# A hybrid decoder layer on eight cores: the last two blocks of normed rows stay in SBUF from the first to the second stage, and each stage's first two weights are loaded in the stage before it

**Profiler page.** One profiled execution on the slowest core, in us unless ns is written; L12 is line 12 of the kernel. 1 busy time (PEld: TensorE's weight loads), 2 busy tenths in 40 slices (PEclk: granted clock), 3 DMA queues, 4 the chain that ended last, 5 costly groups with the idle time before them and its releaser, 6 DMA issues. The chain is left out here.

```text
span 1010.1 us, 15646 instructions; the slowest of 8 cores (900.0 to 1010.1 us)
## 1 busy us (share of the span) xinstructions
PE 850.2 (84%) x5672; PEld 708.3 (70%) x5672; DVE 620.4 (61%) x1047; ACT 439.0 (43%) x909; POOL 376.8 (37%) x457
## 2 busy tenths in 40 slices
PE   0579888998897888784799999999948599999993
PEld 0468888986886776562587978787726488888882
DVE  0587698977998949632344545444635659676642
ACT  2575634566533555352332323333234547464540
POOL 1464535452537442221023322232310128646452
PEclk9999999999997897587699999999968799999997
DMA  3625769667874442201744030100019457755401
GB/s 118 220 66 116 148 150 149 170 143 173 133 179 98 131 114 61 65 11 61 267 138 126 1 126 2 49 1 1 2 39 369 128 185 240 226 164 199 142 21 43
DMA packets 114845, 120.68 MB, mean 119 GB/s; under 512 B 31783, under 2 KB 97831, under 8 KB 114745
## 3 DMA queue, kind: packets, MB, share of 16 engines
q1 hardware_dynamic: 114745, 119.44, 42.9%
HBM read 93.33 MB, written 26.08 MB: 118 GB/s over the span
## 5 line engine op out<-in xcount | busy, mean ns | idle before, releaser
L1415 PE MATMUL bg_ring<-bg_u,bg_kept 128*128 128x388 f32 (+6 forms) x728 | 124.6, 326 | 7.3 <-POOL bg_kept L878 4.6
L1415 PEld LDWEIGHTS bg_ring<-bg_u,bg_kept 128*128 128x128 f32 (+1 forms) x728 | 106.9, 191 | 16.6 <-issue 10.1
L1415 PE MATMUL bg_ring<-bg_u,bg_left 128*128 128x388 f32 (+2 forms) x600 | 103.1, 330 | 6.8 <-ACT bg_stage L945 3.3
L1828 POOL TENSOR_TENSOR bs_a_row<-bs_a_row,bs_c_row 128x768 f32<-128x768 f32 (+2 forms) x40 | 56.7, 1418 | 134.6 <-DVE bs_c_row L1922 134.6
L1415 PEld LDWEIGHTS bg_ring<-bg_u,bg_left 128*128 128x128 f32 x600 | 97.3, 196 | 8.8 <-ACT bg_stage L945 3.8
L1163 DVE SCALAR_TENSOR_TENSOR bg_out<-bg_stage,bg_conv_w,bg_out 128x384 f32<-128x384 f32 (+2 forms) x120 | 92.0, 769 | 13.4 <-ACT bg_stage L945 9.5
L2005 PE MATMUL bs_acc<-bs_w_hi,bs_u 128*128 128x512 f32 x224 | 76.8, 415 | 16.2 <-DMA bs_u<-bu_d 13.0
L2005 PE MATMUL bs_acc<-bs_u,bs_w_hi 128*128 128x384 f32 (+1 forms) x320 | 77.3, 327 | 0.0
L2714 PE MATMUL bf_b_up<-bf_up_hi,bf_u_hi 128*128 128x512 f32 x176 | 69.5, 395 | 1.5 <-DVE bf_u_lo L2659 1.5
L2714 PE MATMUL bf_b_up<-bf_up_lo,bf_u_hi 128*128 128x512 f32 x176 | 69.2, 393 | 0.0
L2714 PE MATMUL bf_b_up<-bf_up_hi,bf_u_lo 128*128 128x512 f32 x176 | 69.0, 392 | 0.0
(11 more groups left out here) (272 smaller groups left out, 1897.4 us busy)
## 6 DMA issues: line engine op xcount, KB each, us to landing
bf_w_raw<-w_units SPq DMA_DIRECT2D x44, 512.0 KB, 4.7
bf_w_raw<-w_rows SPq DMA_DIRECT2D x30, 512.0 KB, 5.1
bu_d<-bg_u SPq DMA_DIRECT2D x26, 512.0 KB, 7.1
bs_u<-bu_d SPq DMA_DIRECT2D x6, 1536.0 KB, 11.4
bg_region<-bproj SPq DMA_DIRECT2D x26, 256.0 KB, 4.0
bg_x_in_t<-w_in SPq DMA_DIRECT2D x12, 512.0 KB, 5.1
bg_x_in_t<-h SPq DMA_DIRECT2D x10, 512.0 KB, 4.8
bproj<-bg_out SPq DMA_DIRECT2D x24, 192.0 KB, 3.2
```

Source lines behind the costliest of these rows:

```text
L1415: last = nc.tensor.matmul(to, weights(tile, wt)[:, k, 0:m], u[:, p, b % 2, k, cols], start=(j == 0), stop=(j == len(parts) - 1))
L1828: nc.gpsimd.tensor_tensor(a_row[:, r, :, 0:w], a_row[:, r, :, 0:w], c_row[:, r, :, 1:w + 1], ALU.mult)\
```

**Timings so far.**

| what | value |
|---|---|
| time, median of 3 runs | 1013.65 us (1009.9 to 1015.55) |
| the profiled execution | 1012.16 us, span of its slowest core (core 2) 1010.1 us |
| core 0 and core 4 (arm e) | 900.0 and 907.1 us |
| core 1 (arm d) | 998.7 us |
| core 5 (arm c) | 991.8 us |
| core 2 (arm b) | 1010.1 us, mean granted clock 0.919 |
| cores 3, 6, 7 (arm a) | 948.6, 950.0, 966.1 us |
| busy on core 2: PE, DVE, ACT, POOL | 850.2 (84%), 620.4 (61%), 439.0 (43%), 376.8 us (37%) |
| DMA on core 2 | 120.68 MB, mean 119 GB/s |

**Computes.**

```python
u = rmsnorm(h, attn_pre_norm)
q_g, k_g, v_g, a_g, b_g, z_g, q_s, k_s, v_s = split(u @ w_in)      # 1024 x 3592
y_g = gated_deltanet(q_g, k_g, v_g, a_g, b_g, z_g, ...)            # 4 heads of 128, short causal conv, chunks of 64, gated norm
y_s = stick_breaking(q_s, k_s, v_s, sb_norm_w)                     # 8 heads of 64
h = h + rmsnorm(concat([y_g, y_s]) @ w_out, attn_post_norm)
# stick_breaking: A[t, s] = sigmoid(z_ts) * prod_{s<j<t} (1 - sigmoid(z_tj)), s < t; y = rmsnorm(A @ v)
x = rmsnorm(h, ffn_pre_norm)
f = causal_dwconv(x @ w_ffn_up) + conv_b                           # 1024 x 5632, 3 taps
gate, up = split(f)
h = h + rmsnorm((gelu(gate) * up) @ w_ffn_down, ffn_post_norm)     # 2816 x 1024
```

**Change tried.** The two blocks of rows that the first stage handles last are no longer stored and reloaded: `u` is one tile that lives over both stages, and the second stage reads its first two key blocks where the first stage left them. The first two key blocks therefore must be the last two blocks of the first stage, which they were not on arm b, so arm b's key blocks go from 3, 3, 3, 3 and 2 tiles to 3, 2, 3, 3 and 3 tiles. A tile `raw` of two weights lives over all three stages; the first stage loads the second stage's first two weights into it once its own weights are split, and the second stage loads the third's in the same way. At the start of the third stage the two weights are cast and split ahead of `y`, where before a half of `y` and a weight took turns. The hunks on the third stage are shown for arms a and b (`out_and_ffn_rows`); those of the other arms are alike.

```diff
@@ -62,7 +63,7 @@
     Arm("d", [366], False, [(0, 3), (3, 6), (6, 9)], [(0, 3), (3, 6), (6, 9)], [(6, 9), (3, 6), (0, 3)]),
     Arm("c", [286], False, [(0, 3), (3, 6), (6, 9), (9, 12)], [(0, 3), (3, 8), (8, 12)], [(9, 12), (6, 9), (3, 6), (0, 3)]),
     Arm("b", [254], True, [(0, 3), (3, 6), (6, 9), (9, 11), (11, 14)], [(0, 3), (3, 8), (8, 11), (11, 14)],
-        [(11, 14), (8, 11), (5, 8), (2, 5), (0, 2)]),
+        [(11, 14), (9, 11), (6, 9), (3, 6), (0, 3)]),
     Arm("a", [126, 126, 126], True, [(0, 3), (3, 6), (6, 9), (9, 11), (11, 14), (14, 17)], [(0, 3), (3, 9), (9, 14), (14, 17)],
...
@@ -322,7 +322,7 @@
         add(("ZO",), ("P", NBK - 1, NL - 1, last_share))
         add(("QN1",), ("SILQ", GH - 1))
         add(("QN2",), ("QN1",))
-        for t in range(NT):
+        for t in range(BLOCKS[NBK - 2][0]):
             for part in range(2):
                 add(("SPILL", t, part), ("X2", t, 1))
 
@@ -462,9 +462,8 @@
     with ExitStack() as ctx:
         m_ = Pool(nc, ctx, arm.tag + "g")
         kept = m_.sb("kept", [P, KEPT, 2, KT, P], F32R)
-        u = m_.sb("u", [P, 2, 2, KT, HX + 3 * P], F32R)
         region = m_.sb("region", [P, 4, KT, P])
-        x_in_t = m_.sb("x_in_t", [P, 2, D])
+        x_in_t = raw
         junk_x = m_.sb("junk_x", [P, D], mybir.dt.bfloat16)
         w_row = m_.sb("w_row", [P, D])
...
@@ -786,12 +785,16 @@
                         sp.wait_ge(zero_ok, 3)
                         for b in range(NBLK):
                             sp.dma_start(corner(b, u_o, n), tt_d[c, :, b].rearrange("h i j -> i h j")).then_inc(uo_in[n], 16)
+            sp.wait_ge(wl_ok, NL + NS)
+            for n in range(2):
+                sp.dma_start(raw[:, n], w_sb[n]).then_inc(next_in, 16)
             sp.wait_ge(out_ok, sum(len(out_lanes(s)) for s in OUT_STEPS))
             sp.dma_start(y_t[0:GH].rearrange("t p k -> p t k"), z[:, :, QW - W:]).then_inc(y_stored, 16)
             sp.wait_ge(qs_stored, 16 * sum(kind == "sb_q" for kind, _ in SHORT_TILES))
-            for b in range(2):
-                sp.wait_ge(spilled[b], spilled_by(NBK + (NBK + b) % 2))
+            for b in range(min(2, NBK - 2)):
+                sp.wait_ge(spilled[b], spilled_by(NBK - 2 + (NBK - 2 - b) % 2))
             sp.wait_ge(y_stored, 16)
+            sp.wait_ge(next_in, 32)
 
...
@@ -1638,6 +1641,11 @@
     TILES_IN = KEY_COLS // P
     LAST_Q = Q_TILES - 1
     W_UNITS = 8
+    assert list(KEY_BLOCKS[0:2]) == [arm.blocks[-1], arm.blocks[-2]]
+
+    def slot(b):
+
+        return (len(arm.blocks) - 1 - b) % 2
 
     def tiles_of(b):
         return list(range(*KEY_BLOCKS[b]))
@@ -1718,8 +1726,7 @@
 
     with ExitStack() as ctx:
         m_ = Pool(nc, ctx, arm.tag + "s")
-        u = m_.sb("u", [P, 2, 2, KT, KEY_COLS], F32R)
-        w_raw = m_.sb("w_raw", [P, 2, D])
+        w_raw = raw
...
         @block.sync
         def _(sp):
             def load_w(n):
-                if n >= 2:
-                    sp.wait_ge(wl_ok, n - 1)
+                sp.wait_ge(wl_ok, n - 1)
                 sp.dma_start(w_raw[:, n % 2], w_sb[n]).then_inc(w_in[n % 2], 16)
 
-            def load_u(b, half=None):
+            def load_u(b):
                 c0, w = start_of(b), width(b)
-                ks, sem = (slice(0, KT), u_in[b % 2]) if half is None else (slice(half * 4, half * 4 + 4), u_first[half])
                 for part in range(2):
-                    sp.dma_start(u[:, b % 2, part, ks, 0:w].bitcast(F32), u_d[part, :, ks, c0:c0 + w]).then_inc(sem, 16)
-
-            load_w(0)
-            load_u(0, 0)
-            load_w(1)
-            load_u(0, 1)
+                    sp.dma_start(u[:, part, slot(b), :, HX:HX + w].bitcast(F32), u_d[part, :, :, c0:c0 + w]).then_inc(u_in[b % 2], 16)
+
             for n in range(2, 4):
                 load_w(n)
             sp.dma_start(q_raw[:], proj_q[8:12].rearrange("t p k -> p t k")).then_inc(q_in, 16)
@@ -1784,18 +1785,21 @@
                 sp.dma_start(tile[:], dram).then_inc(const_in, 16)
             for n in range(4, W_UNITS):
                 load_w(n)
-            load_u(1)
             for b in range(2, NBLK):
                 sp.wait_ge(proj_ok, proj_at["k", b - 2, PAIRS - 1] + 1)
                 load_u(b)
+            sp.wait_ge(wl_ok, W_UNITS)
+            for n in range(2):
+                sp.dma_start(raw[:, n], w_next[n]).then_inc(next_in, 16)
             for p in range(PAIRS):
                 sp.wait_ge(y_ok, p + 1)
                 sp.dma_start(y_t[GH + p], y[:, p, QW - W:]).then_inc(stored, 16)
             sp.wait_ge(stored, 16 * PAIRS)
+            sp.wait_ge(next_in, 32)
 
         def u_loaded(b):
 
-            return 32 * (b // 2 + b % 2)
+            return 32 * (b // 2)
 
         @block.gpsimd
...
@@ -1841,7 +1845,8 @@
 
             def hi(n):
                 if n < W_UNITS:
-                    act.wait_ge(w_in[n % 2], 16 * (n // 2 + 1))
+                    if n >= 2:
+                        act.wait_ge(w_in[n % 2], 16 * (n // 2))
                     nc.scalar.copy(w_hi[:, n], w_raw[:, n % 2]).then_inc(wh_ok, 1)
 
             def take(i):
@@ -1977,28 +1982,26 @@
         def _(pe):
             def project(i):
                 kind, b, n = PROJ[i]
-                s, a = b % 2, acc[i % 2]
+                s, a = slot(b), acc[i % 2]
                 if i >= 2:
                     pe.wait_ge(taken_ok, i - 1)
                     if PROJ[i - 2][0] == "k":
                         pe.wait_ge(klo_ok, K_PROJ.index(PROJ[i - 2]) + 1)
-                if n == 0 and kind == "v":
-                    pe.wait_ge(*((u_in[s], u_loaded(b)) if b else (u_first[0], 32)))
+                if n == 0 and kind == "v" and b >= 2:
+                    pe.wait_ge(u_in[b % 2], u_loaded(b))
                 if kind == "k" and b == 0:
                     pe.wait_ge(wl_ok, 4 + n + 1)
                 for k in range(KT):
                     if i == 0:
                         if k % 2 == 0:
                             pe.wait_ge(wl_ok, k // 2 + 1)
-                        if k == KT // 2:
-                            pe.wait_ge(u_first[1], 32)
                     if kind == "v":
-                        unit, c0 = k // 2, off(b, tiles_of(b)[n])
+                        unit, c0 = k // 2, HX + off(b, tiles_of(b)[n])
                         right = [w[:, unit].rearrange("p (k c) -> p k c", k=2)[:, k % 2] for w in (w_hi, w_lo)]
-                        left = [u[:, s, part, k, c0:c0 + P] for part in range(2)]
+                        left = [u[:, part, s, k, c0:c0 + P] for part in range(2)]
                         to = a[:]
                     else:
-                        right = [u[:, s, part, k, 0:width(b)] for part in range(2)]
+                        right = [u[:, part, s, k, HX:HX + width(b)] for part in range(2)]
                         left = [w[:, 4 + n, k * P:(k + 1) * P] for w in (w_hi, w_lo)]
                         to = a[:, 0:width(b)]
...
+def out_and_ffn_rows(nc, arm, y_t, h0, w_units, w_rows, post_v, pre_v, ident_d, conv_w_d, conv_b_d, ffn_v, out_r, stored, raw):
 
 
 
@@ -2394,7 +2402,7 @@
     UB, TB = (3, 3) if R == 1 else (2, 2)
     with ExitStack() as ctx:
         m_ = Pool(nc, ctx, arm.tag + "f")
-        w_raw = m_.sb("w_raw", [P, RAW, D])
+        w_more = m_.sb("w_more", [P, RAW - 2, D])
...
@@ -2441,6 +2449,9 @@
         ON_POOL = [n for n, (kind, i) in enumerate(UNITS) if (kind == "up" and i % 4 == 3 and i > 3) or (kind == "row" and i >= KT and i % 2)]
         ON_DVE = [n for n in range(NU) if n not in ON_POOL]
 
+        def w_raw(n):
+            return raw[:, n % RAW] if n % RAW < 2 else w_more[:, n % RAW - 2]
+
         def low_done(n):
 
             return (lo_pool, ON_POOL.index(n) + 1) if n in ON_POOL else (lo_dve, ON_DVE.index(n) + 1)
@@ -2467,11 +2478,10 @@
                 if n >= RAW:
                     sp.wait_ge(*low_done(n - RAW))
                 src = w_rows[i] if kind == "row" else w_units[KT + i].rearrange("p k m -> p (k m)")
-                sp.dma_start(w_raw[:, n % RAW], src).then_inc(w_in[n % RAW], 16)
+                sp.dma_start(w_raw(n), src).then_inc(w_in[n % RAW], 16)
 
             for e, ks in enumerate(HALVES):
                 sp.dma_start(y_raw[:, ks], y_t[ks].rearrange("k p n -> p k n")).then_inc(y_in[e], 16)
-                load_w(e)
             for n in range(2, RAW):
                 load_w(n)
             sp.dma_start(x[:], h0[MAX_ROWS - W:].rearrange("(r p) d -> p r d", p=P)).then_inc(x_in, 16)
@@ -2496,7 +2506,7 @@
             def lo(n):
                 hi_, lo_ = parts(n)
                 pool.wait_ge(wh_ok, n + 1)
-                nc.gpsimd.tensor_tensor(lo_, w_raw[:, n % RAW], hi_.bitcast(F32), ALU.subtract).then_inc(lo_pool, 1)
+                nc.gpsimd.tensor_tensor(lo_, w_raw(n), hi_.bitcast(F32), ALU.subtract).then_inc(lo_pool, 1)
...
                 kind, i = UNITS[n]
-                act.wait_ge(w_in[n % RAW], 16 * (n // RAW) + 16)
+                if n >= 2:
```

(71 more changed lines are left out.)

1 line of the change is left out of this document (removed).

**Outcome.** The kernel now needs 1.5% less time.

| | before | after |
|---|---|---|
| time, median of 4 runs | 1014.14 us | 998.75 us |
| ratio, 95% interval | | 0.985 (0.9809 to 0.989) |
| profiled execution, its time and the span of core 2 | 1012.16, 1010.1 us | 999.65, 997.4 us |
| core 0, 1, 3 | 900.0, 998.7, 948.6 | 889.0, 976.8, 937.8 |
| core 4, 5, 6, 7 | 907.1, 991.8, 950.0, 966.1 | 881.4, 987.4, 942.3, 951.1 |

Core 2 stays the slowest core, and it ends 12.7 us earlier in the profiled execution; the median of the runs fell by 15.4 us. In the fastest of the four executions after the change core 5 ended last, at 995.5 us, and core 2 at 991.4, so core 2 has all but caught up with core 5 and a further gain on it alone would hardly show in the time.

A forecast was written before the change was run, and what follows sets the result against it. Core 2 (arm b) sets the time, with TensorE the bound from 498 to 700 us. The terms 6.0 + 1.7 + 1 - 2 gave about 7 us, so 1007 us, range 998 to 1015.

The forecast's parts named there:

- The wait at the start of the second stage: First seam, core 2: with rows and first weight in SBUF, TensorE starts near 479.6 instead of 483.65 us, 4.0 us gained.
- The gaps of the first projection: Second stage, 484 to 498 us: loads of weights 1 to 3 land earlier, returning 2 of 3.25 us of TensorE gaps.
- The head start is kept through the attention: 498 to 700 us: TensorE is busy 198.06 of 202 us, so a head start of 6 us is kept.
- The new key blocks of arm b: Closing 19 us of attention: wider last units lengthen it by some 2 us net, as the total of matmuls stays.
- The seam to the third stage: First matmul at 762.17 us waited for a weight's low part; weights split first, plus faster y loads, gain 1.7 us.
- the sum of 1.4 and 0.3 us: Third stage's start: 1.4 us from y alone setting the first matmul, perhaps 0.3 from y loads without weights beside them.
- The first stage: Ten spills of 512 KB fewer, worth perhaps 1 us; the order on every engine comes from a newly computed schedule.
- The strongest way to slower: First stage's new order costs arm b some 6 us, the wider last block 6 more, giving 1019 us; slower 0.12.

**Why the prediction was right in direction and about half in size.**

It forecast 1007 us, a gain of 7 us, in a range of 998 to 1015; the measured 998.75 us lies inside, near its fast end, with about twice the gain. Two causes of like size carry the gain of the slowest core, core 2. The first is the one that it named, the start of the second stage: with rows and weights in SBUF that core starts the stage's matmuls 4.1 us sooner and has its first keys 7.9 us sooner, counted from the end of the first stage, and with the rest of the attention and the next seam everything behind the first stage takes 11.1 us less (539.0 to 527.9 us). The second it had put at 1 us, the ten stores of 512 KB that the first stage no longer issues: put back into the changed kernel they cost core 2 a mean of 8.5 us (standard error 2.5), although behind the first stage it was as fast to 0.5 us. The two come from single traces and from means of few executions, and their sum of 19.6 us is more than the 15.4 by which the median fell. The mean of core 2 fell by 17.5 us (from 1012.2 in five executions of the kernel before to 994.7 in three), and in the fastest execution after the change core 5 ended last. Point by point:

- **The wait at the start of the second stage, forecast 4.0 us.** Measured 4.1 (7.84 to 3.74). Both parts are needed: with the weights early and the rows reloaded TensorE still waited for the rows and started 1.1 us sooner than before, with the rows kept and the weights loaded late 2.0 us sooner, with both 4.0.
- **The gaps of the first projection, forecast 2 us.** These gaps gave back 1.6 us: TensorE waited twice, 0.7 and 2.5 us, for the second and the third weight before, and 0.3 and 1.4 us after (the prediction had put the gaps down to a fourth weight as well, for which it never waited). But the projection got 4.0 us shorter, 13.96 to 9.97 us from its first to the start of its last matmul. The other 2.4 us are a term that the prediction left out, the clock: a 512-column matmul was long (0.63 us on the timeline) for 14 us before and for 4.9 us after, at a granted clock of 0.51 and 0.78 in the two windows. How long it stays long is not fixed by the waits alone. With the stores alone taken away, which leaves this start as it was, the matmuls turned short 3.6 us after the first one, and were long again for 3.4 us soon after a wait of 3.9 us. With the full change and the stores cut to an eighth they turned short 4.2 us after the first one and were long again for some 2.5 us after waits of 0.8 and 2.0 us, and the first keys came 36.5 us after the end of the first stage instead of 34.3. So a part of the 2.4 us may be chance, although with the new key blocks alone they were long for 14 us as before. The Trainium skill, in "TensorE: Matmul & The Clock Gate", section "HAM oscillation — how this bites in real kernels", describes waits for data that bring the clock back to its lower level again and again. The falls after the waits of 3.9 and of 2.0 us agree; the trace before shows none, as its matmuls were long throughout, at 0.51.
- **The head start is kept through the attention.** Right. TensorE was busy 198 of 202 us from 498 to 700 us in both kernels, and nothing was given back.
- **The new key blocks of arm b, forecast a loss of 2 us.** Wrong in sign: a gain of 1.8. With that line alone changed, the stretch from the first keys to the end of the attention took 228.1 us instead of 229.9. The prediction argued that the total of matmuls stays, and it does in columns but not in time: a matmul of the key projections with a low part of a weight took a mean of 275 ns over 150 columns, 280 over 256, 291 over 278 and 335 over 384 (the last and the first before, the others after the change). Two blocks of 384 and 150 columns cost 335 + 275 ns for a pair of matmuls, two of 256 and 278 cost 280 + 291, 39 ns less, and with the products of the high parts (36 ns less a pair) all key projections took 125.3 us of TensorE instead of 128.9, 3.6 us less. TensorE's busy time fell by 4.4 us between the first and the last keys, and the tail, where the prediction had looked, did grow, by 3.2 us.
- **The seam to the third stage, forecast 1.7 us.** Measured 1.7, and it is the early weights': with the rows kept and the weights loaded at the stage's start it took 18.7 us, about as before (19.0), with early weights 16.8 to 17.3. That the sum of 1.4 and 0.3 us fits to the tenth is luck in part: the splits ahead of `y` gave 1.3 us behind the stage's start, a faster load of `y` gave nothing (its cast began 4.0 us after the stage's start before and 4.1 after), and 0.4 us came ahead of the stage's start, for which no cause was looked for.
- **The first stage, forecast 1 us.** This is the term with the largest error. By the runs the ten stores are worth a mean of 8.5 us on core 2 when they are put back into the changed kernel, and 10.9 us (standard error 3.8) when they alone are taken out of the kernel before. They were in flight together with the loads of the short weights: with all stores a load took a median of 5.7 us (before) or 6.7 (all stores put back into the changed kernel) to land, with them cut to an eighth 5.0, without them 3.9. The Trainium skill, "DMA: Bandwidth & Descriptors", section "Issuing engines are not separate DMA queues", has all of a core's DMAs on the same 16 engines, interleaved; the landing times agree, though here one engine issues them all, and the DMA share of 230 to 280 us was 0.79 before and 0.42 after. The build-time scheduler made another order as well: with the stores cut to an eighth but left in the old order, only 10 of 20 us of the projections' head start were there. The last projection with the last short weight began 21.5 us earlier than before, but the stage ends with the recurrence, a serial chain between TensorE and VectorE. Its output steps began at 440.3 to 445.3 us in four kernels with all stores and at 429.3 to 435.3 in three without the ten, a mean of 10.2 us earlier, and what was left of that at the stage's end was a matter of the clock. The same output steps took 30.4 us at a granted clock of 0.94 (before), 34.2 at 0.80 (after), and 45.8 at 0.50 (the stores alone taken away). So the one trace after the change shows 5.4 us at the start of these steps and only 1.6 at their end. What set the clock there stays open.
- **The strongest way to slower** had two parts, a first stage that the new order makes slower and a slower last block. Neither came: both were gains.

**What to carry to other kernels.**

At a seam between stages, count a late first load as its own wait, then the further waits behind it, and then look at the granted clock of the stretch: here 4.1 us of wait went with 1.6 us of further waits and 2.4 us of longer matmuls. When a store or load is dropped, look not only at who waited for it but at which weight loads stood in the queues beside it, and then at whether the stage's end hangs on those weights or on a serial chain that will eat the gain. When work is regrouped, price it by the duration at each width from the trace, not by columns: here two middling widths were cheaper than a wide and a narrow one. Where a stage ends in a serial chain that leaves TensorE partly idle, read its clock before its length: the same steps took from 30.4 to 45.8 us, more than the whole gain of this change.

**What the runs showed of the hardware.**

A float32 matmul of the key projections took a mean of 275 ns over 150 columns and 280 over 256: in this range the width was almost free, while 384 columns took 335. In the first projection of the second stage a 512-column matmul turned from 0.63 to 0.39 us on the timeline 4.9 us after the first one in the changed kernel, 14 us after it in the kernel before, and 3.6 us after it in the kernel before without its last ten stores; there it was long again for 3.4 us soon after a wait of 3.9 us, and in the changed kernel with the stores cut to an eighth for some 2.5 us after waits of 0.8 and 2.0 us. The last steps of the recurrence, 182 matmuls with TensorE busy 23.4 of 30.4 us where the clock was high, ran at granted clocks from 0.50 to 0.94 in eight kernels and took 30.4 us at 0.94, 31.4 at 0.89, 34.2 at 0.78 and 0.80, 42.5 at 0.58 and 45.8 at 0.50, while the busy times of the other engines stayed the same. The longest of them added 15.4 us to a stage whose last projections were as early as with the full change. A load of 512 KB took a median of 3.9 us to land with few stores beside it and 5.7 to 6.7 us beside stores of 512 KB.
